# Output projection, routing, experts and final norm in one block, with sorted tokens and result rows finished in three early parts

### What is the reference?

```python
mixed = (g_a * (o_a.reshape(B, T, W_A) @ p_a) + g_b * (o_b @ p_b)) @ w_o
x = x + mixed
h = rmsnorm(x, norm_ffn)
...
grp_logits = (hf @ w_grp).astype(jnp.float32)
g_idx = jnp.argmax(grp_logits, axis=-1).astype(jnp.int32)
p_grp = jnp.take_along_axis(grp_prob, g_idx[:, None], axis=-1)
...
top_v, top_i = lax.top_k(in_grp, TOP_K_IN_GROUP)
weights = jax.nn.softmax(top_v, axis=-1) * p_grp
...
yb = (jax.nn.silu(xb @ we_gate[e]) * (xb @ we_up[e])) @ we_down[e]   # 1024 -> 256 -> 1024
out = ... .add(yb * w_b[:, None])                                    # two experts per token
x = x + out
y = rmsnorm(x, norm_final)
```

### What does the change do?

The three last stages become one block, `stage_experts`. What does not change is the order of the products on TensorE. These parts do:

- x1 itself is stored to DRAM and gathered for the experts. The row's norm factor goes with the table entry and is applied as a scale in Silu and in the product with up. Each expert's result becomes weight * y + x1, in one VectorE operation over 128x1024 where ScalarE and VectorE did half each; the routing weights are doubled, so that the sum of a token's two rows is twice the wanted value, and the norm's epsilon is multiplied by 4.
- y2 is filled from the constants once, nine writes of 1 MB, in the recurrent branch's front stage.
- The tokens are sorted by group (`sort_tokens`), and the order is scattered to DRAM. Experts of one group take six tiles. After each of the first three groups, 224 result rows (two parts of 112) are gathered from y2 in sorted order, added, normed and scattered into the output while later groups run. The last 384 rows follow in three parts of 128 after the last expert.
- The further rounds also run when a group prefix has fewer tokens than the rows taken early, and then the early parts are repeated.
- Semaphores are cleared after `stage_mix`, with a barrier.

```diff
+FIN_ROWS = 224
...
+            if len(e.sems) > 100 or stage is stage_mix:
...
+                if n < 3 + NTT:
+                    sp.dma_start(e.y2_d.rearrange("(u p x) (h d) -> u p (x h) d", p=P, x=2, h=2)[n - 3],
+                                 e.const[:, 0:512].unsqueeze(1).to_broadcast([P, 4, 512])).then_inc(y2_filled, 16)
...
+HALF_ROWS = FIN_ROWS // 2
+FINALS = tuple((HALF_ROWS * i, HALF_ROWS) for i in range(2 * (GR - 1))) + tuple(
+    (at, P) for at in range(FIN_ROWS * (GR - 1), NT, P))
+N_EARLY = 2 * (GR - 1)
+PER_GROUP = EPG * R // P
...
+        fy = over_x1[:, 0:NFB * 2 * D].rearrange("p (b j d) -> p b j d", b=NFB, j=2)
+        gain = over_x1[:, NFB * 2 * D:(NFB * 2 + 1) * D]
...
+        def gather_results(pool, i, b, done):
+            n = FINALS[i][1]
+            pool.indirect_dma_start(out=fy[0:n, b].rearrange("p j d -> p (j d)"), out_offset=None,
+                                    in_=e.y2_d.rearrange("(t j) d -> t (j d)", j=2),
+                                    in_offset=bass.IndirectOffsetOnAxis(ap=fent[0:n, i, 0:1], axis=0),
+                                    bounds_check=NTT * P - 1, oob_is_err=False).then_inc(done, 16)
+
+        def scatter_results(pool, i, b, done):
+            n = FINALS[i][1]
+            pool.indirect_dma_start(out=a["y"], out_offset=bass.IndirectOffsetOnAxis(ap=fent[0:n, i, 0:1], axis=0),
+                                    in_=fy[0:n, b, 1], in_offset=None, bounds_check=NTT * P - 1,
+                                    oob_is_err=False).then_inc(done, 16)
...
+        def result_rows(dve, n, u, w, done):
+
+            dve.scalar_tensor_tensor(y[0:n, u].rearrange("p (c d) -> p c d", c=2), yp[0:n], w,
+                                     x[0:n, u].rearrange("p (c d) -> p c d", c=2), ALU.mult, ALU.add).then_inc(done, 1)
+
+        def add_results(dve, n, b, done):
+            dve.tensor_tensor(fy[0:n, b, 0], fy[0:n, b, 0], fy[0:n, b, 1], ALU.add).then_inc(done, 1)
+
+        def more_rounds(eng, body, repeat):
+
+            eng.wait_ge(count_set, 1)
+            longest = eng.value_load(e.count[0:1, 0:1], min_val=0, max_val=NT)
+            with eng.If(longest > R):
+                with eng.Fori(1, e.CAP // R) as r:
+                    with eng.Fori(0, NE) as ex:
+                        body(r * NE + ex - NE, ex, r)
+                for i in range(N_EARLY):
+                    repeat(i)
...
+                sp.wait_ge(added, t + 1)
+                sp.dma_start(e.x1_d[t * P:(t + 1) * P, :], e.x1[:, t]).then_inc(x1_stored, 16)
...
+                if g == 1:
+                    sp.wait_ge(ordered, 16 * NTT)
+                    early = FIN_ROWS * (GR - 1)
+                    sp.dma_start(fent[0:HALF_ROWS, 0:N_EARLY], e.order_d[0:early].rearrange("(i p) k -> p i k", p=HALF_ROWS)
+                                 ).then_inc(fent_loaded, 16)
+                    sp.dma_start(fent[:, N_EARLY:], e.order_d[early:].rearrange("(i p) k -> p i k", p=P)).then_inc(fent_loaded, 16)
+                    sp.wait_ge(x1_stored, 16 * NTT)
+                    sp.dma_start(gain, a["norm_final"].to_broadcast([P, D])).then_inc(gain_loaded, 16)
...
+            pool.wait_ge(order_ready, 1)
+            for t in range(NTT):
+                pool.indirect_dma_start(out=e.order_d, out_offset=bass.IndirectOffsetOnAxis(ap=place_of[:, t:t + 1], axis=0),
+                                        in_=rent[:, t, 0], in_offset=None, bounds_check=NT - 1, oob_is_err=False).then_inc(ordered, 16)
+
+            def results_in(tiles):
+
+                for u in range(NW):
+                    pool.wait_ge(scattered[u], 16 * ((tiles + NW - 1 - u) // NW))
+
+            def load(i):
+                if i >= NFB:
+                    pool.wait_ge(f_stored[i % NFB], 16 * (i // NFB))
+                gather_results(pool, i, i % NFB, f_loaded[i % NFB])
+
+            def store(i):
+                pool.wait_ge(f_out, i + 1)
+                scatter_results(pool, i, i % NFB, f_stored[i % NFB])
+
+            for t in range(TILES):
+                g, at = divmod(t, PER_GROUP)
+                if at == PER_GROUP - 1 and g:
+                    store(2 * g - 2)
+                    store(2 * g - 1)
+                pool.wait_ge(y_ready, t + 1)
+                scatter_rows(pool, y[:, t % NW], ent[:, t, 1:2], scattered[t % NW])
+                if t + NW < TILES:
+                    gather_rows(pool, x[:, t % NW], ent[:, t + NW, 0:1], gathered[t % NW])
+                if at == 0 and g:
+                    if g == 1:
+                        pool.wait_ge(fent_loaded, 32)
+                        pool.wait_ge(gain_loaded, 16)
+                    results_in(t)
+                    load(2 * g - 2)
+                    load(2 * g - 1)
...
+            for i in range(N_EARLY, len(FINALS)):
+                load(i)
+            for i in range(N_EARLY, len(FINALS)):
+                store(i)
+            for b in range(NFB):
+                pool.wait_ge(f_stored[b], 16 * ((len(FINALS) + NFB - 1 - b) // NFB))
...
+            def deviation(i, b, sums, squares, roots, k):
+                n = FINALS[i][1]
+                act_e.wait_ge(sums, k + 1)
+                act_e.activation(fy[0:n, b, 1], fy[0:n, b, 0], ACT.Square, accum_out=fstat[0:n, 0, i:i + 1]).then_inc(squares, 1)
+                act_e.wait_ge(squares, k + 1)
+                act_e.activation(fstat[0:n, 1, i:i + 1], fstat[0:n, 0, i:i + 1], ACT.Sqrt, scale=1.0 / D,
+                                 bias=e.eps[0:n, 2:3]).then_inc(roots, 1)
...
+            low(0)
+            for t in range(TILES):
+                if t + 1 < TILES:
+                    low(t + 1)
+                act_e.wait_ge(made_gu, t + 1)
+                after(act_e, acted, t - 1)
+                act_e.activation(act_g[:, t % 2], gu[t % 2][:, 0:DE], ACT.Silu, scale=scale(t)).then_inc(silu, 1)
+                g, at = divmod(t, PER_GROUP)
+                if at == PER_GROUP - 2 and g:
+                    for i in (2 * g - 2, 2 * g - 1):
+                        deviation(i, i % NFB, f_sum, f_sq, f_std, i)
...
+            def sort_tokens():
+
+                in_group, upto, begin = (groups[:, n] for n in range(3))
+                do(dve.tensor_copy(total[:, 0:NE], rp[:, 480:480 + NE]))
+                do(dve.reduce_sum(in_group, total[:, 0:NE].rearrange("p (g k) -> p g k", g=GR), X))
+                do(dve.tensor_scalar(in_group, in_group, 0.5, None, ALU.mult))
+                do(dve.tensor_tensor_scan(upto, e.ones[:, 0:GR], in_group, 0.0, ALU.mult, ALU.add))
+                st.done(dve.tensor_tensor(begin, upto, in_group, ALU.subtract))
+                do(dve.tensor_tensor(total[:, NE:NE + GR - 1], e.c("early_rows"), upto[:, 0:GR - 1], ALU.subtract))
+                do(dve.reduce_max(total[:, NE + GR - 1:], total[:, 0:NE + GR - 1], X))
+                dve.tensor_copy(e.count[:], total[0:1, NE + GR - 1:]).then_inc(count_set, 1)
...
+                dve.tensor_copy(place_of[:], s[:, 15]).then_inc(order_ready, 1)
...
+            def total_of(i):
+                dve.wait_ge(f_loaded[i % NFB], 16 * (i // NFB + 1))
+                add_results(dve, FINALS[i][1], i % NFB, f_sum)
+
+            def finish(i, b, roots, inverses, outs, k):
+                n = FINALS[i][1]
+                dve.wait_ge(roots, k + 1)
+                dve.reciprocal(fstat[0:n, 2, i:i + 1], fstat[0:n, 1, i:i + 1]).then_inc(inverses, 1)
+                dve.wait_ge(inverses, k + 1)
+                dve.scalar_tensor_tensor(fy[0:n, b, 1], fy[0:n, b, 0], fstat[0:n, 2, i:i + 1], gain[0:n], ALU.mult,
+                                         ALU.mult).then_inc(outs, 1)
...
-                dve.tensor_tensor(act[:, t % 2], act_g[:, t % 2], gu[t % 2][:, DE:2 * DE], ALU.mult).then_inc(acted, 1)
+                dve.scalar_tensor_tensor(act[:, t % 2], gu[t % 2][:, DE:2 * DE], scale(t), act_g[:, t % 2], ALU.mult,
+                                         ALU.mult).then_inc(acted, 1)
+                g, at = divmod(t, PER_GROUP)
+                if at == PER_GROUP - 2 and g:
+                    total_of(2 * g - 2)
+                    total_of(2 * g - 1)
+                if at == PER_GROUP - 1 and g:
+                    for i in (2 * g - 2, 2 * g - 1):
+                        finish(i, i % NFB, f_std, f_rstd, f_out, i)
...
-def stage_final(e):
...
+            for i in range(N_EARLY, len(FINALS)):
+                total_of(i)
+            for i in range(N_EARLY, len(FINALS)):
+                finish(i, i % NFB, f_std, f_rstd, f_out, i)
```

More of the change, by code:

```diff
@@ L2157, in stage_out_and_route @@
-    e.moe_ent = e.moe_w.enter_context(nc.sbuf_tensor("moe_ent", [P, NE * R // P, 4], I32))
-    x_zero = sem("moe_x_zero")
-    BATCHES = ((0, 4), (4, 7), (7, NTT))
-    with memory(e) as (sb, ps), nc.Block() as block:
+    ent_loaded = [sem(f"ent_loaded{b}") for b in range(4)]
+    gu_loaded, wd_loaded = ([sem(f"{n}_loaded{b}") for b in range(NW)] for n in ("gu", "wd"))
```

(235 more changed lines are left out.)

436 lines of the change are left out of this document (87 added, 349 removed).

### What does the profiler show before the change?

One profiled execution on the slowest core, in us unless ns is written; L12 is line 12 of the kernel. 1 busy time (PEld: TensorE's weight loads), 2 busy tenths in 40 slices (PEclk: granted clock), 3 DMA queues, 4 the chain that ended last, 5 costly groups with the idle time before them and its releaser, 6 DMA issues. The chain is left out here.

```text
span 1699.0 us, 29331 instructions
## 1 busy us (share of the span) xinstructions
PE 1548.8 (91%) x12215; PEld 904.7 (53%) x12215; DVE 613.7 (36%) x1306; ACT 377.3 (22%) x733; POOL 314.3 (19%) x383
## 2 busy tenths in 40 slices
PE   7999998989999999899979998999998499999960
PEld 4664464555878888567657764444554133333310
DVE  4203144432266547415523332452245111111117
ACT  3002154443233321122212111121111111111103
POOL 3001155652200000242233200000001211111101
PEclk9999999999999999999989998999999699999985
DMA  6603499998201012341232108226203499999927
GB/s 224 240 18 112 135 334 331 367 326 310 63 26 37 25 37 58 98 131 50 71 58 58 58 28 327 87 76 240 95 37 125 143 345 405 399 393 407 396 85 297
DMA packets 98164, 299.50 MB, mean 176 GB/s; under 512 B 27736, under 2 KB 38168, under 8 KB 87504
## 3 DMA queue, kind: packets, MB, share of 16 engines
q1 hardware_dynamic: 72144, 231.74, 37.0%
q0 software_dynamic: 24592, 61.59, 11.1%
q10 hardware_dynamic: 1296, 4.29, 0.7%
HBM read 258.74 MB, written 46.68 MB: 180 GB/s over the span
## 5 line engine op out<-in xcount | busy, mean ns | idle before, releaser
L1168 PE MATMUL rw_pp<-rows,rw_w 128*128 128x264 f32 x960 | 217.7, 387 | 0.0
L1481 PE MATMUL gate_p<-rows,gate_w 128*128 128x352 f32 x672 | 207.3, 465 | 0.4 <-DMA gate_w<-in_w_in 0.4
L1168 PEld LDWEIGHTS rw_pp<-rows,rw_w 128*128 128x128 f32 x960 | 181.6, 190 | 33.4 <-issue 2.8
L1481 PEld LDWEIGHTS gate_p<-rows,gate_w 128*128 128x128 f32 x672 | 125.9, 191 | 72.7 <-ACT u_rw L1631 5.2
L2528 PE MATMUL moe_gu<-wgu,rows 128*32 128x512 f32 (+1 forms) x640 | 124.3, 613 | 2.3 <-ACT rows L2546 1.2
L2528 PE MATMUL moe_gu<-late,rows 128*32 128x512 f32 (+1 forms) x640 | 122.6, 599 | 0.0
L2214 PE MATMUL x_p<-late 128*128 128x512 f32 x256 | 113.1, 595 | 0.0
L1446 POOL DMA_DIRECT2D t_ring<-t_blocks x128 | 69.3, 549 | 140.7 <-DVE tt L1700 134.5
L2214 PEld LDWEIGHTS x_p<-late 128*128 128x128 f32 x256 | 47.4, 190 | 55.2 <-issue 55.2
L453 POOL DMA_INDIRECT rows<-in_cache_kT,page_index x41 | 41.7, 1018 | 187.4 <-PE fox_b L509 100.1
L928 DVE CUSTOM_DVE_ANT_0 fox_work<-fox_a,fox_work 128x1024 f32<-128x1024 f32 (+7 forms) x64 | 47.1, 754 | 67.3 <-PE fox_a L609 49.4
(11 more groups left out here) (427 smaller groups left out, 2359.3 us busy)
## 6 DMA issues: line engine op xcount, KB each, us to landing
wgu<-in_we_gu SPq DMA_DIRECT2D x16, 2048.0 KB, 13.7
late<-in_we_gu SPq DMA_DIRECT2D x16, 2048.0 KB, 12.3
wd<-in_we_down SPq DMA_DIRECT2D x16, 1024.0 KB, 9.5
late<-in_we_down SPq DMA_DIRECT2D x16, 1024.0 KB, 12.6
rows<-in_cache_kT SPq DMA_DIRECT2D x41, 256.0 KB, 4.6
gate_rows<-u_rw SPq DMA_DIRECT2D x54, 176.0 KB, 1.9
rows<-in_cache_v SPq DMA_DIRECT2D x34, 256.0 KB, 7.7
mix_gate<-gate_rows SPq DMA_DIRECT2D x16, 528.0 KB, 4.0
```

Of the source, the lines that this page charges most:

```text
L1168: mm = pe.matmul(pp[u % 2][:, c, 0:QN], w[:, n % 2, k, :] if n else e.w_first[:, k, :], e.xnT[:, k, at:at + QN], start=(i == 0), stop=(i = ...
L1481: mm = pe.matmul(out[:, 0:GATE_N], gw[:, j % 2, k, :], e.xnT[:, k, at], start=(k == 0), stop=(k == KD - 1))
```

### How long did it take before?

| what | value |
|---|---|
| time, median of 3 runs | 1700.83 us (1698.77 to 1706.15) |
| the profiled execution's own time | 1700.74 us |
| its span in the profile | 1699.0 us |
| mean granted TensorE clock | 0.96 |
| TensorE (PE) busy | 1548.8 us, 91% |
| VectorE (DVE) busy | 613.7 us, 36% |
| ScalarE (ACT) busy | 377.3 us, 22% |
| GpSimd (POOL) busy | 314.3 us, 19% |
| DMA | 299.50 MB, mean 176 GB/s |

### What was predicted before the run?

It took the expert stage as bound by PE with DMA equally full, then a tail without PE. Terms -28 - 2 + 7 + 3 = -20 us gave 1681 us, range 1667 to 1698.

### Faster or slower?

Change in run time: +0.91%.

The change made the kernel slower: 1719.15 us against 1702.18 us, medians of ten runs each, a ratio of 1.0091 with a 95% interval of 1.007 to 1.0111. The prediction was 1681 us.

What follows compares the result with a forecast made beforehand.

Steps and rivals of the forecast that it cites:

- the stage is bounded by TensorE with DMA just as full: Expert stage: one tile per 12.2 us, PE busy 40.00 of 40 us, DMA share 1.00 at 399 GB/s.
- a tail without TensorE: After the last y store at 1644.1 us, nine tiles pass through VectorE's adds and product until 1699 us, without PE.
- the two candidates for a loss: Expert stage: added row reads and writes charged at 7 us, and VectorE's added adds and products at 3 us.
- the price of the early transfers: Expert stage: 8.3 MB more at 399 GB/s, up to 18 us of full DMA, charged at 7 us.
- the slower case of the prediction: Expert stage: all 18 us become PE waits, VectorE and ScalarE cost 8 more, tail returns 20; near 1707 us; slower 0.08.
- VectorE's extra work: Expert stage: added adds and products delay the copy that PE needs, three times about 1 us.
- The tail: After the last y store: six of nine final pieces leave, 5 + 9 + 5 + 7 us remain, 28 us less.
- The merge of the blocks: Stage border at 1340 us: a block end goes and the third and fourth gather start earlier, about 2 us less.

### Why was the prediction wrong?

The change was forecast to save 20 us and cost 17. The main cause of the slowdown: each early gather covered 112 partitions, and while such gathers ran, the DMA engines moved about 250 GB/s with a full share, which slowed the expert weights with them. With the gathers over 128 partitions, and everything else as in the change, the kernel took 1696.66 us instead of 1719.15 us. The expert stage, from the first to the last store of y (the result rows of the experts), shrank from 315.3 to 294.7 us.

Step by step, against what the prediction said:

- That the stage is bounded by TensorE with DMA just as full, and that a tail without TensorE follows, was right. So were the two candidates for a loss, the transfers and the extra work on VectorE.
- The failed step is the price of the early transfers. The prediction took 8.3 MB at the old rate, up to 18 us, and charged 7 us. Measured are 29.6 us of expert stage (315.3 with all, 285.7 us with the early engine work but without its transfers). Of these, 9.0 us stay when the gathers cover 128 partitions (294.7 against 285.7): that is the price of the transfers when they run fast, close to the 7 us. The other 20.6 us went away with the 112 partitions, though more bytes were moved. Even the slower case of the prediction kept the rate of 399 GB/s and so had no place for them.
- How the transfers cost TensorE time: three times about 15 us at about 250 GB/s, weights of the gate and up products that land in 15.2 instead of 12.8 us (median in the stage), and 21.0 us of TensorE waiting for weights. That is 19.4 us more than the 1.6 us of the kernel with the early engine work but no early transfers. The rest is the clock: during a wait in each of the three stretches it fell, and the stretches of 5 us with the fall had a mean granted clock of 0.64 and 0.68, then 0.67 and 0.65, then 0.84, 0.50 and 0.98. If it was at either 1.2 or 2.4 GHz, that is about 20 us at the lower level, in which one 128x512 product took 1.1 us instead of 0.59, so about 10 us of work were lost (an estimate). 19.4 and 10 make up the 29.6 us. With the gathers over 128 partitions the waits for weights were 8.9 us, 7.3 more than the 1.6 us, and the clock fell once more (0.66 in 1495 to 1500 us), which cost about 1.7 us by the same estimate. The two make up the 9.0 us.
- VectorE's extra work was forecast at three times 1 us, and the early work on VectorE and ScalarE measured 4.1 us (285.7 against 281.6 us without any early part). It didn't come in three equal parts: 2.2 us of wait and 1.5 us of a product at the lower clock lie in the last tile.
- The tail was forecast 28 us shorter, at 5 + 9 + 5 + 7 us, and is 19.9 us shorter (35.0 against 54.9 us). From the last store of y to the last gather's issue and landing it took 16.6 us (forecast 14), the add, root and product 5.4 us (5), and from there to the end 13.0 us (7). The last output transfers are over near 1707 us and the span ends at 1715.3 us; what fills these last 8 us isn't shown by the trace and stays open. Before, the span ended 4.0 us after the last output store was issued; after the change, 11.8 us.
- The merge of the blocks was forecast to gain 2 us. From the last scatter into the table of the experts to the first store of y it took 32.3 instead of 36.4 us, so at the border itself 4.1 us were gained. But that scatter was issued 5.9 us later (1332.7 against 1326.8), and the first product with W_o already 6.4 us later (1178.7 against 1172.3), so that the first store came 1.7 us later. The prediction had no term for the stages ahead. What delays them is open; 3.7 of the 6.4 us were there at the last product of the recurrent branch, a point that lies up to 5.8 us apart among the variants.
- The stage without early parts takes 281.6 us, as before (280.8): the sort, the folded x1 and the single block are no cause.

What makes 112 partitions slow: two halves of 64 partitions, with the bytes and places of the fast 128, were slow too (8 KB packets of 516 to 580 ns against 310 to 318, kernel 1732.47 us). So an uneven count for each engine is not needed for the slow form, since 64 rows can be dealt evenly to 16 engines, four to each. Both slow forms spread a gather over fewer partitions than 128. The Trainium skill, DMA: Bandwidth & Descriptors, section on the descriptor swizzle, says that in a transfer over 128 partitions each engine writes partitions behind one port of its own. The Trainium skill, SBUF — State Buffer, section on the DMA port swizzle, says that 64 partitions reach only half of the 16 ports. By these two sections no engine shares a port with 128 partitions, and two share one with 64. The times fit that: packets took 1.6 to 1.9 times as long with 64. Which engine wrote which partition isn't in the trace, and neither section gives the dealing for 112 partitions. So the effect of the partition count is shown, and the port is an explanation that fits but isn't shown. That the reads from DRAM became slower by the other dealing, or that the larger number of gathers cost the time in the variant with halves, was not tested.

Both sections speak of one transfer by itself. Here the weights, transfers over all 128 partitions on another queue, slowed as well (54 against 38 us of engine time for each MB). The Trainium skill, DMA: Bandwidth & Descriptors, section on back-pressure in remote DMA, says for transfers between cores that a saturated port at the destination also holds up other engines that share the path to it. The slowed weights would fit that, though the transfers here are not of that kind, and no run here shows the mechanism.

### What carries over to other kernels?

Where DMA engines are full, look at the GB/s beside the DMA share: a full share at a lower rate means that the transfers themselves take longer (here 8 KB packets of about 500 instead of 315 ns), and counting bytes then misses the price. For a gather that runs beside other loads, try all 128 partitions, with copies of rows if need be: 14% more bytes in the early gathers made this kernel 22.5 us faster, and splitting them into halves of 64 partitions made it 35.8 us slower again. Other counts than 112, 128 and twice 64 were not tried. Work moved out of a tail into a stage that runs at its limit pays there too: even with fast gathers, a tail 20 us shorter left a gain of only 0.5%.

### What was not expected of the hardware?

- Gathers of 112 rows of 8 KB ran at 261 GB/s with a share of 1.02, with no other load beside them. Gathers of 128 rows in the tail of the kernel whose early gathers covered 128 partitions reached 333 GB/s with a share of 0.86.
- During or right behind the slow gathers, TensorE waited 3.8, 3.8 and 6.1 us for weights, and during each of these waits its granted clock fell to the lower level; another wait of 3.8 us, up to 1541.6, left it at 1.00.
- The slow gathers raised the engine time of the weight loads on another queue from 38 to 54 us for each MB.
- An indirect store and the next gather into its buffer formed a chain of about 9 us for each part in the tail, of which the store's landing took 5.9 to 6.3 us. With all parts behind the experts the tail was 83.2 us long, against 54.9 us in the kernel before.
